# Second layer's expert weights: half of the tenth matrix ahead of the stage, then eight single loads

## What was changed

The list of the second layer changes in its first part: matrix 9 goes to slot 9 and no longer to slot 8, matrices 10 to 17 go singly to slots 0, 4, 5, 6, 7, 3, 1, 2, and from matrix 18 on the cycle of pairs is (4, 5), (6, 7), (2, 3), (0, 1). `FORE` is the number of the matrix in slot 9, here 9. Its first half is issued by the new `fore_load`, without a wait, right behind the seven loads of the cross attention; its second half is issued where the whole matrix stood in the list, after `x_w1` 1, which frees slot 8.

```diff
-STREAM1, _ = expert_stream(((8,), (0,), (4, 5), (6, 7), (3,), (1,), (2,), (8,), (0,), (4,)),
-                           ((6, 7), (2, 3), (0, 1), (4, 5)), ())
+STREAM1, _ = expert_stream(((8,), (0,), (4, 5), (6, 7), (3,), (1,), (2,), (HALVES,), (0,), (4,), (5,), (6,), (7,), (3,),
+                            (1,), (2,)), ((4, 5), (6, 7), (2, 3), (0, 1)), ())
+
+
+FORE = [keys[0][1] for keys, slots, _ in STREAM1 if slots == (HALVES,)]
+assert len(FORE) == 1
+FORE = FORE[0]
...
         for n, (name, count) in enumerate(ready):
             sp.wait_ge(*past(name, count, 0 if name == "kvx" else layer))
             stream_load(sp, layer, n)
+        if layer == 1:
+            fore_load(sp)
         experts_loads(sp, layer, len(ready), HELD[layer])
...
         parts = slot_parts(slots[0])
         w = UNIT // len(parts)
         for x, part in enumerate(parts):
+            if layer == 1 and m == FORE and x == 0:
+                sp.wait_ge(*past("x_w1", 1, layer))
+                continue
             sp.dma_start(part, src[:, c % 2, x * w:(x + 1) * w]).then_inc(sem, 16)
+
+    def fore_load(sp):
+        src = w_v[FORE % 6 // 2][PAIRS + FORE // 6]
+        sp.dma_start(slot_parts(HALVES)[0], src[:, FORE % 2, 0:UNIT // 2]).then_inc(landed[HALVES], 16)
```

## The computation

```python
def hierarchical_moe(xn, wg, bg, we, be, w1, w3, w2):
    ...
    gates = gp * ep / jnp.sum(ep, axis=-1, keepdims=True)
    expert_id = gi * EXPERTS_PER_GROUP + ei
    y = _expert_dispatch(xt, expert_id, gates.astype(xt.dtype), w1, w3, w2)

    def expert_block(args):               # in _expert_dispatch
        xblk, eid = args
        hid = jax.nn.silu(xblk @ w1[eid]) * (xblk @ w3[eid])
        return hid @ w2[eid]

def reference(...):
    h = x
    for l in range(DEPTH):                # DEPTH = 2
        h = h + hybrid_mixer(rms_norm(h, g_mix[l]), ...)
        h = h + memory_cross_attention(rms_norm(h, g_ca[l]), rms_norm(mem, g_mem[l]), ...)
        h = h + hierarchical_moe(rms_norm(h, g_moe[l]), ...)
```

## The kernel as it stood

| | |
|---|---|
| median time of 3 runs | 1479.2 us |
| lowest and highest | 1478.15 and 1480.51 us |
| the profiled execution, its own time | 1476.05 us |
| its span in the profile | 1474.2 us |
| TensorE matmul, share of the span busy | 83% |
| queue q1 (all weight loads), share of 16 engines | 79.2% |
| HBM read | 481.41 MB |

### One profiled run, no edit

The page is one execution under the profiler, slowest core; times in us unless marked ns, Lnnn a source line. Parts: engine busy times, 40 slices in busy tenths (PEclk is TensorE's granted clock), DMA queues, the critical chain, the costliest instruction groups (busy, mean ns, idle before and its releaser), DMA issues.

```text
span 1474.2 us, 21436 instructions
## 1 busy us (share of the span) xinstructions
PE 1230.8 (83%) x9416; PEld 825.7 (56%) x9416; DVE 425.3 (29%) x977; ACT 295.8 (20%) x669; POOL 35.2 (2%) x43
## 2 busy tenths in 40 slices
PE   9999999998796786677789999998977757667776
PEld 7786758575563454344458785866544434444433
DVE  3776102342021121121224783125212202122122
ACT  3464102120111101000122642221101000100012
POOL 0210000000000000000000400000000000000000
PEclk9999999999898988887899999998989888988789
DMA  9433655379999999999996231863999999999996
GB/s 324 162 115 143 247 205 205 128 295 428 431 429 432 431 427 429 435 427 429 434 347 227 84 141 57 343 285 127 428 436 428 430 429 431 431 427 431 434 426 262
DMA packets 53563, 484.93 MB, mean 329 GB/s; under 512 B 13796, under 2 KB 18140, under 8 KB 37724
## 3 DMA queue, kind: packets, MB, share of 16 engines
q1 hardware_dynamic: 53180, 482.99, 79.2%
q10 hardware_dynamic: 288, 0.52, 0.1%
HBM read 481.41 MB, written 2.10 MB: 328 GB/s over the span
## 4 chain that ended last, share of the span: by engine, by line
PE 50%; DMA 43%; DVE 3%; ACT 2%; issue 2%; POOL 0%; SPq 0%; DVEq 0%; ACTq 0%; POOLq 0%
DMA arena<-in_moe_w 24%; DMA ring<-in_moe_w 17%; PE ps L1618 10%; PE ps L1105 9%; PE ps L1471 4%; PE ps L1267 4%; PE ps L1526 4%; PE ps L2063 3%; PE ps L1636 2%; PE ps L1443 2%; PE ps L1451 2%; PE ps L1875 1%; PE ps L1116 1%; DMA const<-in_moe_w 1%; PE ps L1824 1%
## 5 line engine op out<-in xcount | busy, mean ns | idle before, releaser
L1618 PE MATMUL ps<-ring,xnT 128*32 128x256 f32 x2560 | 205.4, 470 | 115.9 <-DMA ring<-in_moe_w 107.6
L1618 PEld LDWEIGHTS ps<-ring,xnT 128*32 128x32 f32 x2560 | 109.2, 130 | 207.7 <-issue 126.2
L1618 PE MATMUL ps<-arena,xnT 128*32 128x256 f32 x1424 | 120.0, 494 | 84.0 <-DMA arena<-in_moe_w 79.5
L1105 PE MATMUL ps<-xnT,ring 128*128 128x256 f32 (+1 forms) x768 | 170.5, 381 | 1.4 <-DVE xnT L468 1.0
L1105 PEld LDWEIGHTS ps<-xnT,ring 128*128 128x128 f32 (+1 forms) x768 | 141.1, 186 | 28.3 <-issue 5.3
L1976 DVE SCALAR_TENSOR_TENSOR arena<-arena,ps 128x256 f32<-128x256 f32 x32 | 13.5, 421 | 475.4 <-ACT arena L1922 475.4
L1618 PEld LDWEIGHTS ps<-arena,xnT 128*32 128x32 f32 x1424 | 64.5, 137 | 139.0 <-DMA arena<-in_moe_w 81.8
L1922 ACT ACTIVATE arena<-ps 128x256 f32<-128x256 f32 x32 | 12.3, 383 | 565.5 <-PE ps L1618 565.5
L1636 PEld LDWEIGHTS ps<-arena,xn 128*128 128x128 f32 x448 | 109.3, 335 | 10.4 <-issue 10.0
L2063 PE MATMUL ps<-ring,arena 128*32 128x256 f32 x1696 | 100.5, 389 | 17.0 <-ACT arena L1931 11.4
L1636 PE MATMUL ps<-arena,xn 128*128 128x128 f32 x448 | 113.2, 406 | 0.0
(11 more groups left out here) (289 smaller groups left out, 1226.0 us busy)
## 6 DMA issues: line engine op xcount, KB each, us to landing
ring<-in_moe_w SPq DMA_DIRECT2D x60, 4096.0 KB, 26.9
arena<-in_moe_w SPq DMA_DIRECT2D x26, 4096.0 KB, 24.1
ring<-in_moe_w SPq DMA_DIRECT2D x13, 2048.0 KB, 14.6
ring<-in_w_in SPq DMA_DIRECT2D x10, 2048.0 KB, 8.4
ring<-in_ca_wkv SPq DMA_DIRECT2D x7, 2048.0 KB, 9.6
ring<-in_w_out SPq DMA_DIRECT2D x4, 2048.0 KB, 7.8
ring<-in_ca_wq SPq DMA_DIRECT2D x4, 2048.0 KB, 12.0
ring<-in_ca_wo SPq DMA_DIRECT2D x4, 2048.0 KB, 19.7
```

Source lines behind the costliest of these rows:

```text
L1105: ins = pe.matmul(ps[0:m, 4 + n % 2, b * T:(b + 1) * T], w[:, k, c0 + b * P:c0 + b * P + m], xnT[:, k, :], start=(k == 0), stop=(k == NK - 1))
L1618: ins = pe.matmul(out, lhs(e, k), half_of(s, k, fh), start=(k == 0), stop=(k == NK - 1))
```

## Forecast, written ahead of the run

The prediction took the second layer, about 1030 to 1450 us, to be bound by its weight stream: 2.44 us gained by the early half, at most 0.8 us back for single loads, sum -2.4, perhaps -1.7 us, giving 1476.8 us (1475.2 to 1478.8).

## Timing with the edit

Run time stayed within half a per cent, down by 0.15%.

The changed kernel takes 1476.54 us (median of 22 runs, 1472.28 to 1477.81), the kernel before 1478.16 us (22 runs, 1476.61 to 1480.51). The ratio is 0.9985 with a 95% interval of 0.9979 to 0.9991: about 2.2 us faster, interval 1.3 to 3.1 us (the medians themselves are 1.62 us apart). A gain is there, and it is small.

The account below looks back on a forecast made before the run.

Parts of the forecast that it names:

- What bounds the stretch: Second layer, about 1030 to 1450 us: bound by its weight stream, DMA engines 0.99 to 1.00 busy at some 430 GB/s.
- the landing at 1450.6 us: End of the second layer's weight stream: the last matrix was claimed to land at 1450.6, with TensorE's work on it behind.
- The size: Half of matrix 9, 1.05 MB, moved into the hole before the restart at 1029.54: 2.44 us gained at 429 GB/s.
- The single loads: Second layer's refills: six more matrices going singly may run at 418 instead of 429 GB/s, at most 0.8 us back.
- The queue's depth: At every wait of the new list two to four matrices (10 to 20 us) stay queued; effect put at 0.
- the danger: Matrix 18's wait for the third pair's w1 product drains the queue some 5 us: about 1481.8 us; slower 0.07.
- The early half's own cost: Matrix 9's first half, loaded in the hole before the restart, costs nothing: TensorE needs matrix 9 only in the second pair.
- The total: Whole kernel: 1476.8 us, range 1475.2 to 1478.8; faster 0.30, within 0.2% 0.63, slower 0.07.

## Looking back

### Why the prediction was right

**What bounds the stretch.** The prediction said that from the restart of the second layer's weight stream, near 1030 us, to the landing of the last matrices the DMA queue alone sets the time, so that only bytes behind the restart count. That held: the DMA engines moved 430 GB/s over 1050 to 1440 us before and after. The main cause of the gain is the 1.05 MB half of matrix 9 that is loaded in the idle stretch ahead of the restart. With the new list of slots kept but both halves loaded in the stage, the gain was gone: ratio to the kernel before 1.0002 (0.9993 to 1.0011), against 0.9985 (0.9979 to 0.9991) for the whole change. With the early half alone in the old list it was there: 0.9987 (0.9978 to 0.9996). With the other half of matrix 9 left out as well, 0.9959 (0.9946 to 0.9973).

**A row read wrongly.** The prediction took the landing at 1450.6 us for that of the last matrix. It is that of matrices 92 and 93, the last pair's w3; matrices 94 and 95 (w2) are issued behind them and land later, the last at 1460.69 in the changed kernel:

```profile
1427.72 32.97 DMA ring<-in_moe_w
```

The slip changed no term of the sum, since these two go through the same queue and move with it.

**The size.** The prediction priced the half at 1.05 MB / 429 GB/s = 2.44 us. From the issue of the restart to the use of matrices 92 and 93 the traces gave:

| kernel | restart to matrices 92, 93, us | to the end of the span, us |
|---|---|---|
| before | 421.20 | 444.66 |
| the change | 419.13 | 442.56 |
| its list alone, no half early | 421.66 | 445.14 |
| the early half alone, old list | 419.72 | 443.17 |
| the change, and the other half left out | 416.68 | 440.15 |

Within one list, taking away half a matrix gave 421.66 - 419.13 = 2.53 us, and the next half 419.13 - 416.68 = 2.45 us. Both lie within 0.1 us of the price. In the old list the half gave 421.20 - 419.72 = 1.48 us in one trace each, so such a difference of single traces is good to a microsecond at best, and the agreement within 0.1 us is closer than they can vouch for; that the second half brought as much as the first is what carries the size. The Trainium skill ("DMA: Bandwidth & Descriptors", "Where 436 GB/s comes from") puts the ceiling of the SBUF ports at 435 GB/s, by which the half would be worth 2.41 us as an estimate; this case's stream ran at 430 GB/s over 1050 to 1440 us and agrees. The same section has loads from HBM bound at about 358 GB/s, by which it would be an estimated 2.9 us; the measured 430 GB/s decides against it here.

**The single loads.** The prediction gave up to 0.8 us back for six more matrices going singly. The list alone measured 1.0002, so from a gain of 1.0 to a loss of 1.6 us; one trace had it 0.46 us longer (421.66 against 421.20). A cost of zero and of 0.8 us both fit: this term stays unresolved, and with it whether the new list is worth anything by itself. No benefit of it showed.

**The queue's depth: a step that missed.** The prediction counted two to four matrices (10 to 20 us) still queued at every wait of the new list. At the wait that it named as the danger, that of matrix 18, the changed kernel issued the load at 1067.62 us. Behind the restart 8.5 matrices (17.8 MB) had been issued by then. The windows give what was moved, to this wait and to the one of matrix 13 at 1042.56:

```profile
1032.50:1042.56 10.06, 9.59 (x115) 8.01 (x109) 1.27 (x3) 1.80 (x6) 0.00 (x0) 1.00 0.98 390
...
1031.90:1067.62 35.72, 34.76 (x434) 23.26 (x427) 10.88 (x27) 6.60 (x20) 0.00 (x0) 1.00 0.98 410
```

Over 35.72 us at 410 GB/s these are 14.6 MB, so that 3.2 MB, one and a half matrices or some 7 us, were left. At 1042.56 it was 3.4 of 7.3 MB, 1.6 matrices or 8 us. The prediction tied the wait of matrix 18 to the landing of matrix 13. By the same count that landed near 1055, but TensorE came to the third pair only at 1063.77, because it had the second pair to finish (the first line; the second is the third pair's w1 product, and between them it waits for nothing):

```profile
1061.82 1.96 PE ps L2090 x4
1063.77 3.82 PE ps L1632 x63
```

It cost nothing: the DMA engines stayed full (share 1.02, 434 GB/s in 1050 to 1100). But at these two waits the margin lay below the lower end of what was claimed.

**The early half's own cost.** It was put at zero. It landed near 1025.2 us, 6.7 us ahead of the restart, and behind the stream nothing changed: from matrices 92 and 93 to the end all five traces take 23.43 to 23.48 us. Whether it moves the restart can be read from an issue of the first layer, which no edit touches, to the restart: 546.42 us before and 546.76 with the list alone, so without the early half; 547.01, 546.61 and 547.17 in the three kernels with it. The means differ by 0.34 us, no more than the traces of one group do among themselves. A cost of a few tenths can neither be shown nor excluded.

**The total.** Forecast 1476.8 us, measured 1476.54. That the two are 0.3 us apart is in part luck: the forecast took 2.4 us off 1479.2, the median of three runs of the kernel before, and over 22 runs that kernel's median is 1478.16, 1.0 us lower. Taken off this, the same sum gives 1475.8. The fairer comparison is the gain, forecast at 2.4 us, perhaps 1.7, and measured by the ratio at 2.2 us (1.3 to 3.1).

### What to carry to other kernels

In a stretch that a full DMA queue bounds, price a prefetch at its bytes over the queue's rate, provided that it moves in a time in which the queue is idle; here half a matrix of 2 MB was worth 2.5 us of the stream by the traces and 2.2 us of 1478 by the times. Reordering refills brought nothing that could be seen here, where the queue never ran dry: look at the DMA share in the windows before spending an edit on it. When the expected gain is of the size of the scatter between executions, compare traces from a common event onward (here the restart), and double the dose to see whether the time follows.

### What the runs showed of the hardware

The granted TensorE clock in the last pair's w3 product (matrices 92 and 93) made no visible difference to the end. The same 64 matmuls took 5.43 us before and 3.87 us after. The windows over them, before and then after:

```profile
1450.70:1456.20 5.50, 5.46 (x65) 3.29 (x65) 0.00 (x0) 0.00 (x0) 0.00 (x0) 0.69 0.91 384
```

```profile
1451.00:1455.00 4.00, 3.93 (x65) 2.48 (x66) 0.00 (x0) 0.00 (x1) 0.00 (x0) 1.00 0.99 419
```

Before, the granted clock was 0.69 of full speed (a mean of the levels 1.2 and 2.4 GHz), after it was 1.00; in both TensorE had waited some 3 us for the load ahead of it. The faster product saved 1.56 us and then waited 1.57 us for the last matrix; the slower one was followed by no such wait. The way from matrices 92 and 93 to the end was 23.46 and 23.43 us. At 430 GB/s the two last matrices need 9.75 us of queue. After the fast product the last matrix was used 9.76 us behind the start of that product (1460.83 - 1451.07), when it had landed; after the slow one it was used 9.75 us behind the start (1458.56 + 1.93 - 1450.74), when TensorE got there. So the fast case was ended by the load and the slow one by TensorE's own work, at the same time, because the slow product used up just the slack. No run here shows a slower stretch, so how much more would delay the end stays open.
